# One fp32 two-block transformer kernel: loads, weight conversions, head copies and last gate put in another order

### Which function is being tuned?

```python
def first_block(x, ...):                      # h = [16 meta tokens; x]
    xn = rms_norm(h, g0); proj = xn @ w_in    # q, k, v of 8 + 8 heads, forget, 2 gates
    mixed = (sigmoid(g_a) * (fox(...) @ w_o_fox) + sigmoid(g_b) * (stick(...) @ w_o_sb)) @ w_out
    h = h + rms_norm(mixed, g1)
    u = causal_depthwise_conv(rms_norm(h, g2) @ w_up, conv_w, conv_b)      # 2 x 2816
    h = h + rms_norm((gelu(u_gate) * u_val) @ w_down, g3)
    return h[:, 16:]

def second_block(x, p, ...):
    proj = rms_norm(x, g_mix) @ w_in
    a = probs[:, :, 0] - lam * probs[:, :, 1]          # 8 differential heads
    ya = rms_norm(a @ v, g_diff_sub) * (1 - lam_init)
    yr = silu(gr) * rms_norm(retention(qr, kr, vr), g_ret_sub)             # 4 heads
    x = x + (sigmoid(gate_a) * (ya @ w_branch_diff) + sigmoid(gate_r) * (yr @ w_branch_ret)) @ w_out
    x = x + square(relu(rms_norm(x, g_mlp) @ w_ff1)) @ w_ff2               # 4096
    x = x + sigmoid(rms_norm(x, g_ple) @ w_ple_gate) * (p @ w_ple)
    return rms_norm(x, g_final)
```

### What was edited?

It reorders; no matmul and no transfer is added or left out. SyncE waits for an earlier transfer to land before it issues the next one of the opening, and the second weight block is converted in halves, with two semaphores of its own. At the start of the second block, and in the tiles 20 to 22 of its projections, conversions of weights and the copy of the eighth differential head change places with their neighbours. In the last gate the steps of add, square and transpose are dealt out to other tiles, and the fifth square goes to TensorE's sum instead of to GpSimd's.

```diff
@@ -178,7 +178,7 @@
         s_x = [sem("s_x0"), sem("s_x1"), sem("s_x2")]
-        s_rawa, s_h0, s_l0 = sem("s_rawa"), sem("s_h0"), sem("s_l0")
+        s_rawa, s_h0, s_l0, s_h1, s_l1 = sem("s_rawa"), sem("s_h0"), sem("s_l0"), sem("s_h1"), sem("s_l1")
         s_col, s_cst, s_lam, s_p, s_out = sem("s_col"), sem("s_cst"), sem("s_lam"), sem("s_p"), sem("s_out")
@@ -319,12 +319,16 @@
                     s = (i0 + q) % NHL
-                    if i0 + q:
+                    if i0 + q > 1:
                         e.wait_ge(s_lo, i0 + q + 1)
...
                         k = 2 * q + kk
-                        if i0 + q == 0:
-                            e.wait_ge(s_lo if kk else s_l0, 1)
+                        if i0 + q <= 1:
+                            if kk:
+                                e.wait_ge(s_lo, i0 + q + 1)
+                            else:
+                                e.wait_ge((s_l0, s_l1)[i0 + q], 1)
                         mh, ml = wh[:, s, kk * 512:kk * 512 + 512], wl[:, s, kk * 512:kk * 512 + 512]
@@ -837,14 +841,14 @@
                      mid=gate_sum if m == 3 else None).then_inc(s_blk, 1)
-                if m >= 4:
-                    turn_out(m - 4)
-            turn_out(4)
-            turn_out(5)
+                for n in ((0,), (1, 2))[m - 6] if m >= 6 else ():
+                    turn_out(n)
+            for n in range(3, 6):
+                turn_out(n)
             e.wait_ge(s_rs, 7)
-            e.wait_ge(s_sqp, Q_FIN + 4)
+            e.wait_ge(s_sqp, Q_FIN + 3)
             token_sum(qk[:, 0, 0:S], True, False)
-            for m in (5, 6, 7):
+            for m in (4, 5, 6, 7):
                 if m == 6:
@@ -1096,7 +1100,7 @@
                     z_hi(j, (j - 1) % 4, tmpb[:, (2 * j - 1) % 6, 0:S], s_gv, down1(j - 5))
-                if j >= LAG1 and j != FF1 - 1:
+                if LAG1 <= j <= FF1 and j != FF1 - 1:
                     hi_to(down1(j - LAG1) + 4)
@@ -1104,6 +1108,7 @@
                 e.activation(qk[:, k, 0:S], FD(k), ACT.Square).then_inc(s_sqa, 1)
+            hi_to(B_V2 + 2)
             root(3, bank[0][:, 0:S], S, 1024)
@@ -1191,7 +1196,7 @@
                         diff_exp(h)
-                    elif j == 5:
+                    elif j == 5 and h < 7:
                         diff_copy(h)
@@ -1225,6 +1230,10 @@
                     gate2_sigmoid(t - 37)
+                if t == 21:
+                    hi_to(i + 5)
+                    diff_copy(7)
                 pump2(p + 1)
@@ -1287,14 +1296,12 @@
                 x = tmpb[:, m % 6, 0:S]
-                if m >= 4:
-                    gate_square(m - 1)
                 e.wait_ge(s_gq, m + 1)
...
                     hi_to(B_GP + 8)
-                elif m < 4:
-                    gate_square(m - 1)
+                for n in {3: (0,), 4: (1, 2), 5: (3, 4, 5), 6: (6,)}.get(m, ()):
+                    gate_square(n)
             e.preload_act_table_set(EXP_SET)
@@ -1356,11 +1363,18 @@
             first_lo(512, s_hi, s_lo)
-            made["n"] = 1
+            made["n"] = 2
             for k in range(2, KT):
-                if k == 3:
-                    lo_to(2)
                 input_lo(k)
+                if k == 2:
+                    e.wait_ge(s_raw[1], 16)
+                    e.tensor_copy(wh[:, 1, 0:512], raw[:, 1, 0:512]).then_inc(s_h1, 1)
+                    e.wait_ge(s_h1, 1)
+                    e.tensor_tensor(wl[:, 1, 0:512], raw[:, 1, 0:512], wh[:, 1, 0:512].bitcast(F32), ALU.subtract).then_inc(s_l1, 1)
+                    e.tensor_copy(wh[:, 1, 512:1024], raw[:, 1, 512:1024]).then_inc(s_hid, 1)
+                    e.wait_ge(s_hid, 1)
+                    e.tensor_tensor(wl[:, 1, 512:1024], raw[:, 1, 512:1024], wh[:, 1, 512:1024].bitcast(F32),
+                                    ALU.subtract).then_inc(s_lo, 1)
                 if k % 2:
@@ -1648,8 +1662,10 @@
                     z_lo(j, (j - 1) % 4, tmpb[:, (2 * j - 1) % 6, 0:S])
-                if LAG1 <= j < FF1 + LAG1 - 1 and j != FF1 - 1:
+                if LAG1 <= j < FF1 - 1:
                     lo_to(down1(j - LAG1) + 4)
+                elif j == FF1:
+                    lo_to(B_PLE1 + 1)
             for k in range(1, 6, 2):
@@ -1657,8 +1673,8 @@
                     e.tensor_tensor(qk[:, k, 0:S], qk[:, k, 0:S], qk[:, k - 2, 0:S], ALU.add).then_inc(s_sq, 1)
-            lo_to(B_V2 + 2)
-            add_normed(1, FD, COL_G3, rb[:, 1, 0:S], 4, NM, L, N_IN2, COL_GMIX, a2h, a2l, {3: B_V2 + 3, 6: B_V2 + 4})
+            lo_to(B_V2 + 1)
+            add_normed(1, FD, COL_G3, rb[:, 1, 0:S], 4, NM, L, N_IN2, COL_GMIX, a2h, a2l, {1: B_V2 + 2, 3: B_V2 + 3, 6: B_V2 + 4})
             def values2_out(i0, dst, banks, done, roots=None):
@@ -1828,10 +1844,11 @@
             def proj2(t, i, p):
-                if t != 20:
+                if not 20 <= t <= 22:
                     lo_to(i + 4)
                 pump2(p)
-                if t == 20:
+                if t in (20, 22):
                     pump2(p + 1)
@@ -1843,10 +1860,10 @@
                     e.tensor_tensor(to, o, r, ALU.mult).then_inc(s_evD, 1)
-                if t == 20:
+                if t not in (20, 22):
+                    pump2(p + 1)
+                if 20 <= t <= 22:
                     lo_to(i + 4)
-                else:
-                    pump2(p + 1)
             for t in range(24):
@@ -1932,15 +1949,13 @@
             for m in range(8):
-                if m >= 4:
-                    gate_add(m - 1)
                 gate_root(m)
-                if 1 <= m < 4:
-                    gate_add(m - 1)
                 if m in (0, 2):
                     lo_to(B_GP + (7 if m == 0 else 8))
-            gate_add(7)
+                for n in {2: (0,), 3: (1,), 4: (2, 3), 5: (4, 5), 6: (6,), 7: (7,)}.get(m, ()):
+                    gate_add(n)
             e.wait_ge(s_xf, 8)
@@ -2009,7 +2024,7 @@
             square_add(Q_UP2, 2, lambda m: 3 + m % 4, 5, S, 36)
-            square_add(Q_FIN, 0, lambda m: 1 + m % 4, 4, S, 52)
+            square_add(Q_FIN, 0, lambda m: 1 + m % 4, 3, S, 52)
         def sync_engine(e):
@@ -2024,13 +2039,18 @@
             e.dma_start(raw[:, 0, 512:1024], wts[0, :, 512:1024]).then_inc(s_raw[0], 16)
+            e.wait_ge(s_rawa, 16)
             tokens(1, KT + 2 * L, KT + 4 * L)
+            e.wait_ge(s_x[0], 16)
             load(1)
-
-            e.wait_ge(s_x[0], 16)
+            e.wait_ge(s_raw[0], 16)
             tokens(2, KT + 4 * L, KT + 8 * L)
+            e.wait_ge(s_x[1], 16)
             load(2)
+            e.wait_ge(s_raw[1], 16)
             load(3)
+            e.wait_ge(s_x[2], 16)
             e.dma_start(ccol[:, :], fcst).then_inc(s_col, 16)
```

### What does the profiler show before the change?

One profiled execution on the slowest core, in us unless ns is written; L12 is line 12 of the kernel. 1 busy time (PEld: TensorE's weight loads), 2 busy tenths in 40 slices (PEclk: granted clock), 3 DMA queues, 4 the chain that ended last, 5 costly groups with the idle time before them and its releaser, 6 DMA issues.

```text
span 913.9 us, 17839 instructions
## 1 busy us (share of the span) xinstructions
PE 901.0 (99%) x7206; PEld 869.2 (95%) x7206; DVE 681.1 (75%) x1206; ACT 478.5 (52%) x844; POOL 60.5 (7%) x124
## 2 busy tenths in 40 slices
PE   8999999999999999999999999999999999999997
PEld 7899989999999999998999979999999999999996
DVE  7776666778988878889789876786767666666686
ACT  5366354555655545566466544554335544444466
POOL 6023000120000000000001000000102000000001
PEclk9999999999999999999999999999999999999998
DMA  8553443555555556565644353565646656666641
GB/s 318 180 157 117 139 135 119 174 143 181 161 179 191 186 175 194 185 188 163 203 140 134 120 183 117 183 187 174 189 147 189 204 185 185 185 187 185 187 157 47
DMA packets 42689, 154.72 MB, mean 169 GB/s; under 512 B 4720, under 2 KB 5232, under 8 KB 42480
## 3 DMA queue, kind: packets, MB, share of 16 engines
q1 hardware_dynamic: 42608, 153.59, 54.1%
HBM read 152.52 MB, written 1.05 MB: 168 GB/s over the span
## 4 chain that ended last, share of the span: by engine, by line
PE 89%; DVE 6%; ACT 2%; issue 1%; DMA 1%; SPq 0%; DVEq 0%; ACTq 0%
PE bank L272 89%; DVE wl L1323 2%; DMA raw<-in_wts 1%; ACT work L1133 1%; DVE work L1727 0%; DVE work L1708 0%; DVE tmpb L1931 0%; DVE xc L1933 0%; ACT wh L868 0%; DVE work L1725 0%; DVE wh L1319 0%; ACT qk L1285 0%; DVE qk L1746 0%; DVE tmpb L1739 0%; PE bank L452 0%
## 5 line engine op out<-in xcount | busy, mean ns | idle before, releaser
L1323 DVE TENSOR_TENSOR wl<-raw,wh 128x1024 fp32r<-128x1024 f32 x284 | 351.2, 1245 | 96.7 <-ACT wh L868 94.7
L868 ACT ACTIVATE wh<-raw 128x1024 fp32r<-128x1024 f32 x248 | 259.5, 1054 | 158.9 <-PE bank L272 149.0
L272 PE MATMUL bank<-a2h,wh 128*128 128x256 f32 x896 | 253.6, 284 | 0.1
L272 PE MATMUL bank<-a2h,wl 128*128 128x256 f32 x896 | 250.3, 280 | 0.0
L272 PE MATMUL bank<-a2l,wh 128*128 128x256 f32 x896 | 248.3, 280 | 0.0
L272 PE MATMUL bank<-a1h,wh 128*128 128x258 f32 (+1 forms) x800 | 226.3, 285 | 0.7 <-issue 0.6
L272 PE MATMUL bank<-a1h,wl 128*128 128x258 f32 (+1 forms) x800 | 223.7, 281 | 0.0
L272 PE MATMUL bank<-a1l,wh 128*128 128x258 f32 (+1 forms) x800 | 220.2, 282 | 0.0
L272 PEld LDWEIGHTS bank<-a2h,wh 128*128 128x128 f32 x896 | 168.7, 188 | 3.2 <-issue 2.9
L272 PEld LDWEIGHTS bank<-a2h,wl 128*128 128x128 f32 x896 | 168.5, 188 | 0.0
L272 PEld LDWEIGHTS bank<-a2l,wh 128*128 128x128 f32 x896 | 167.6, 188 | 0.3
(11 more groups left out here) (245 smaller groups left out, 1007.9 us busy)
## 6 DMA issues: line engine op xcount, KB each, us to landing
raw<-in_wts SPq DMA_DIRECT2D x284, 512.0 KB, 3.8
csb<-in_cst SPq DMA_DIRECT2D x1, 1428.0 KB, 10.0
out<-va SPq DMA_DIRECT2D x2, 512.0 KB, 3.0
xc<-in_xT SPq DMA_DIRECT2D x1, 544.0 KB, 5.7
raw<-in_wts SPq DMA_DIRECT2D x2, 256.0 KB, 3.6
xc<-in_xT SPq DMA_DIRECT2D x1, 276.0 KB, 3.0
xc<-in_xT SPq DMA_DIRECT2D x1, 272.0 KB, 4.8
va<-in_pT SPq DMA_DIRECT2D x1, 256.0 KB, 4.0
```

Of the source, the lines that this page charges most:

```text
L272: return e.matmul(o, lhsT, rhs, start=start, stop=stop, skip_group_check=True)
L868: e.activation(wh[:, i % NHL, :], raw[:, i % NRAW, :], ACT.Copy).then_inc(s_hi, 1)
L1323: e.tensor_tensor(lo, src, hi.bitcast(F32), ALU.subtract).then_inc(s_lo, 1)
```

### How long did it take before?

| what | before |
|---|---|
| time, median of 3 (lowest to highest) | 916.23 us (914.15 to 916.68) |
| the profiled execution's own time | 915.08 us |
| its span | 913.9 us |
| granted TensorE clock, mean | 0.997 |
| TensorE busy (matmul) | 901.0 us, 99% |
| VectorE busy | 681.1 us, 75% |
| ScalarE busy | 478.5 us, 52% |
| GpSimd busy | 60.5 us, 7% |
| DMA | 154.72 MB, mean 169 GB/s |

### What was predicted before the run?

TensorE's matmuls were taken as the floor; gains of 1.0 + 0.5 + 1.8 + 1.5 = 4.8 us gave 911.4 us, taken as 911.7 us for possible small waits elsewhere, in a range of 909.4 to 914.2 us.

### Faster or slower?

About level: a run takes 0.18% less time than it did.

| what | before | after |
|---|---|---|
| time, median of 20 and 20 runs | 916.53 us | 914.53 us |
| ratio, 95% interval | | 0.9982 (0.9975 to 0.9989) |
| the profiled execution's own time | 915.08 us | 913.75 us |
| its span | 913.9 us | 912.5 us |
| TensorE busy | 901.0 us | 901.9 us |

What follows compares the result with a forecast made beforehand.

Steps and rivals of the forecast that it cites:

- the sign: Whole kernel: faster by over 0.3% at chance 0.76, within 0.3% at 0.2, slower by over 0.3% at 0.04.
- TensorE is the floor: Whole span: TensorE is busy for 99%, so gains lie only where it waits and behind its last gate tile.
- Opening: First two weight blocks: chained loads and the second block converted in halves remove both waits; 1.0 of 1.5 us counted.
- the way to the other side: Constants hold back the fifth weight block, moved conversions make blocks late elsewhere; new waits of 6 us, kernel at 917.5 us.
- Norm: Ahead of the second block: one conversion leaves the path before the squares TensorE waits 0.6 us for; 0.5 us gained.
- Heads' end: Differential heads' end: weight conversions put behind the scaling product on VectorE that TensorE waits 2.2 us for; 1.8 us gained.
- Last gate: Behind the last gate tile: 1.0 us from the sigmoid behind an earlier square, 0.5 us from two transpose pairs; 1.5 us.

### Why was the prediction wrong?

911.7 us was predicted (909.4 to 914.2 us), 914.53 us measured: the sign was right, the size was a third of the forecast one. The main cause: the change gains at two of its four places and loses at the two others. With its edits at the differential heads' end and in the last gate alone put into the kernel before, the kernel took 912.68 us, ratio 0.9954 (0.9941 to 0.9966), against 0.9982 (0.9975 to 0.9989) for the whole. Lined up matmul by matmul, TensorE lost 1.10 us in the opening and 0.70 us at the norm ahead of the second block, and won 2.41 us at the heads' end and 0.60 us in the last gate. Four gains had been added up: 1.0, 0.5, 1.8 and 1.5 us.

- **TensorE is the floor, so what a place wins stays won.** Right, as far as the runs show. With the edits at the heads' end alone the kernel took 2.3 us less than before (ratio 0.9975, 0.9965 to 0.9984), and in the changed kernel TensorE's lag stayed between 1.06 and 1.25 us from 30 to 400 us.
- **Opening: two waits of 0.7 and 0.8 us go, 0.5 us is lost behind them, 1.0 us won.** This step failed, with its sign: 1.10 us were lost. The first wait went. The second stayed at 0.8 us, since loads issued one behind another did not bring the second block sooner (VectorE took it up at 8.78 against 8.68 us). And the constants, issued at 10.94 instead of 6.46 us, held the fifth block back until 21.42 us. The prediction had named that as the way to the other side but priced it in its sum at 0.5 us. The fifth block had landed at 18.08 us and was needed by TensorE at 22.43 us, behind 1.9 us of conversion: 2.4 us of slack against a landing that came 3.3 us later. With the loads issued as before and the second block still converted in halves, TensorE led by 0.73 us there and the kernel took 912.56 us (ratio 0.9972, 0.9961 to 0.9983). With the loads one behind another but the fifth block issued ahead of the constants, its wait of 1.05 us went and the lag was 0.14 us. These two times have intervals that overlap the changed kernel's; it is the traces that tell them apart.
- **Norm: one conversion leaves the path of the squares that TensorE waits 0.6 us for, 0.5 us won.** This step failed too: 0.70 us were lost. The wait for the squares stayed at 0.6 us. A smaller one behind it (0.2 us, for VectorE's sums of squares) went and brought 0.4 us. But the conversion was put between the low parts of the norm's first and second term, where its 1.22 us make the low parts late: 1.1 us lost behind. With the change undone at the norm alone TensorE's lag did not move through the stage. The prediction looked at the wait that the conversion left and not at the chain that it entered.
- **Heads' end: the product stands behind weight conversions; put behind it, they give 1.8 of 2.2 us.** Right in mechanism, and low: 2.41 us. The product that TensorE waited for starts at 525.21 us, ahead of the eviction and of the conversion that stood in front of it, and no other wait came. What the prediction did not name is that this conversion had itself kept VectorE idle for 1.81 us, waiting for ScalarE's copy of the high part, which the change also moved ahead (to 519.65 us).
- **Last gate: 1.0 us for the sigmoid and 0.5 us for two pairs of transposes, 1.5 us won.** Right in direction, with 0.60 us measured; the step that failed is the 1.0 us for a sigmoid that no longer stands behind an earlier square. It still does: the last tile was ready at 902.84 us, its eviction came at 903.85 us and its sigmoid at 904.68 us, behind the seventh tile's add and square. The tile itself was ready 1.2 us sooner than TensorE's lead ahead of the gate accounts for, since a wait and two pairs of transposes left its path, but the way from the tile to the last token sum grew from 3.10 to 3.67 us. With the last tile's eviction put ahead of the seventh's add, and its sigmoid ahead of the seventh's square, that way took 2.96 us.

The Trainium skill, in "DMA: Bandwidth & Descriptors", section "Anatomy of one DMA", puts about 2.0 us of fixed time on each DMA issued from GpSimd, beside its bytes over 436 GB/s. A half block of 256 KB would take an estimated 2.6 us by it. Here, issued from SyncE, the first half block took 2.62 us before and 2.80 us after, so the trace agrees; the second, with more transfers in flight, took 4.62 and 3.26 us. A chain of waits may put such a fixed time between issues. From 10 to 15 us the changed kernel, with its loads issued one behind another, moved 311 GB/s where 425 GB/s had been moved before; how much of that is the fixed time was not tried.

### What carries over to other kernels?

Where one engine is the floor, count each waiting place by how far the floor engine's instructions shift there and not by the waits removed; a place that loses is then seen beside one that wins. Before transfers are put one behind another, list every later transfer in the queue with the time it lands and the time it is needed, the big constants first. A conversion taken out of one chain has to be followed to where it goes: between two steps of another chain it costs its whole length less that chain's slack.

### What did the runs show of the hardware?

The same matmul stream did not take the same time in each execution, with no wait and with a granted clock of 1.00. The stretch from 250 to 395 us (length, then busy time and count of TensorE, its weight loads, VectorE, ScalarE and GpSimd, then the clock, the DMA share and GB/s), in the kernel before:

```profile
250.00:395.00 145.00, 145.00 (x1220) 145.00 (x1219) 117.42 (x195) 76.61 (x116) 0.00 (x0) 1.00 0.60 187
```

and with the change's edits at the differential heads' end alone, which leave the instructions of that stretch as they were:

```profile
250.00:395.00 145.00, 145.00 (x1212) 145.00 (x1211) 116.40 (x195) 75.74 (x113) 0.00 (x0) 1.00 0.57 185
```

1212 matmuls instead of 1220, a mean spacing of 119.9 instead of 119.1 ns, and 1.0 us over the stretch. Of the seven profiles beside that of the kernel before, four (this one among them) showed a like step, 118.7 instead of 117.3 ns, between 585 and 626 us. Why was not tried. A single span can so mislead by 1 us or more, as much as any part here but the heads' end; the shift at the place itself does not.

The opening varies too, and here the clock differs. With the edits at the heads' end alone the second and third matmul of the first block took 0.63 us each, where the kernel before and the kernel after show 0.39 to 0.40 us. The trace's record of the granted clock begins, at 1.00, only at 6.97 us there, against 4.40 us before and 4.97 us after, although TensorE had run the same warm-up matmuls since 1.12 us; ahead of its first entry the record is silent. The next waits hid most of the loss. At the other end, with the edits at the heads' end and in the last gate, the granted clock fell to 0.50 at 904.80 us, ahead of the last token sum, whose four matmuls then stood 0.21 to 0.24 us apart instead of 0.11 to 0.13 us; before and after it fell only behind the sum, at 908.93 and 909.50 us. And behind the opening, two kernels with the opening of before stood at +0.08 and -0.35 us against the profile of before, and the three with the chained opening and its order of constants at +1.10, +1.43 and +1.72 us.
